# Order of the steps in a first block's attention: values behind the scores, reciprocals turned at a step's end, results and reciprocals' rows first in VectorE's step

## The chip, the cores and the metric

The kernel runs on one core of one Trainium2 chip. The metric is the device time of one execution in microseconds (us). The kernel before takes 3305.92 us, the median of 3 runs (3305.87 to 3307.49).

## What is computed

The program is two transformer blocks, one after the other. Only the first block's attention is touched by the change. Its inputs are 1024 tokens of width 1024; the attention has 8 heads of width 64:

```python
q = rms_norm(q.reshape(B, S, N_HEADS, HEAD_DIM), g_q[l]) * (HEAD_DIM ** -0.5)
k = rms_norm(k.reshape(B, S, N_HEADS, HEAD_DIM), g_k[l])
v = v.reshape(B, S, N_HEADS, HEAD_DIM)
y_attn = dilated_mixture(q, k, v).reshape(B, S, D_ATTN)
```

`dilated_mixture` takes three causal attentions (windows 128, 512 and 2048 at strides 1, 4 and 16) and weights them by their sums of exponentials. That equals one causal softmax over all keys in which a key has the logarithm of the number of branches that see it added to its score. The kernel computes this form: scores plus a table, minus the row's maximum, exponential, times the values, times the reciprocal of the row's sum. In the same stretch the kernel computes the rest of the input projection and a gated causal convolution of width 3.

## The kernel before

**Passes and steps.** Two heads are done at a time, so there are four passes (`pp` = 0 to 3). Queries come in tiles of 128 (t = 0 to 7), keys in chunks of up to 512 (`kc`). A tile has one chunk for t < 4 and two for t >= 4 (causal), so a pass has 12 steps: s = 0 to 3 are tiles 0 to 3; s = 4, 5 tile 4; s = 6, 7 tile 5; s = 8, 9 tile 6; s = 10, 11 tile 7. A step is numbered g = 12 * pp + s. Each engine has its own written-out loop over g (TensorE from L1803, VectorE from L1452, ScalarE from L1102), works through it strictly in its order, and waits on semaphores.

**Stages of a tile.** TensorE computes scores two steps ahead (`scores(g + 2)`, L1739). VectorE adds the table and takes the minimum of the negated scores (L1395, "DVE E<-PS,bias"). ScalarE takes the exponential of the whole row (L1057) once its last chunk is there, two passes of one head each, and sums it. TensorE turns (transposes) the exponentials, `turn_probs(g, a)` for head a (L645, `eye_sb,E`). VectorE copies head 0's turned block to SBUF (`take_probs`, L1406), ScalarE head 1's (L1069). TensorE multiplies them with the values (`values`, L1779) into bank 7, over a tile's one or two steps.

**The divisor.** `recip_rows` on VectorE takes the reciprocals of a tile's sums and spreads them over a row tile (L1415, L1419). `turn_recips` on TensorE turns that (L645, `eye_sb,r_rows`) into bank 7's second part. `spread_recips` on ScalarE copies it to `r_cols` (L1077). `result` on VectorE multiplies bank 7 by `r_cols` (L1435) and adds an older tile's squares, `add_attention` (L1426); the squares come from ScalarE's `square_result` (L1085).

**Waits that matter.** Line numbers are those of the kernel before.

```python
# values(g), TensorE
if kc == 0:
    pe.wait_ge(S["a1_rb"], n + 1)        # ScalarE's spread_recips of this tile
pe.wait_ge(S["a1_pt_d"], g + 1)          # VectorE's copy
pe.wait_ge(S["a1_pt_a"], g + 1)          # ScalarE's copy
# scores(g), TensorE
if g:
    pe.wait_ge(S["a1_max"], 2 * g)       # VectorE has read scores(g - 1)
# scores(g), VectorE, first chunk of a tile, head a: the row buffer must have been turned
dve.wait_ge(S["a1_t"], 2 * before + a + 1)
```

**Woven work.** Between these TensorE runs 24-matmul units of the input projection (`unit`, L1702), each in two parts. Each step has one, except s = 6, 7 of pass 0 and s >= 6 of pass 3. In steps s = 0, 4 and 6 ("late") the first part stands behind `turn_probs(g, 0)`, in the others it stands first in the step. In passes 0 to 2 the steps s = 3 and 5 end in `head_sums` (L1717), the sums for the norm of the next pass's keys and queries. VectorE copies those (`take_sums`, L1333), ScalarE takes roots (`root_halves`, L1014, with a table load), VectorE takes reciprocals (L1341, 3.3 us each) and multiplies (L1343). GpSimd splits the projection's weights (L679, L681).

Of the kernel before, what the change touches and what calls it, by code (L numbers as in the profile page):

```python
# [21 lines left out]
NT = T1 // P  # L22
# [166 lines left out]
def build(nc, A, out):  # L189

    ctx = ExitStack()
    with ctx:
# [499 lines left out]
        chunks = [(t, kc) for t in range(NT) for kc in range(t // 4 + 1)]  # L692

        NS = len(chunks)
        last_chunk = {t: chunks.index((t, t // 4)) for t in range(NT)}
# [9 lines left out]
        def woven_unit(pp, s):  # L705

            if pp + 1 == DCT:
                return ("ucb"[s // 2], pp, s % 2) if s < 6 else None
            if s in (6, 7) and pp == 0:
                return None  # L710
            return ("kqvucb"[s // 2], pp + 1 if s < 6 else pp, s % 2)
# [135 lines left out]
        with nc.Block() as block:  # L847
# [116 lines left out]
            def _(act):  # L964
# [106 lines left out]
                def spread_recips(n):  # L1071

                    t = n % NT
                    act.wait_ge(S["a1_rt"], n + 1)
                    if n >= 2:
                        act.wait_ge(S["a1_y"], n - 1)
                    act.activation(r_cols[t % 2][:, :], bank(7, P, P), ACT.Copy).then_inc(S["a1_rb"], 1)  # L1077
# [24 lines left out]
                for g in range(DCT * NS):  # L1102
                    pp, s = divmod(g, NS)
                    woven = woven_unit(pp, s)
                    if pp + 1 < DCT:
                        if s in (9, 10):
                            first_tap(pp, s - 9)
                        if s == 11:
                            square_conv(pp, 0)
                    else:  # L1110
                        if s in (3, 4):
                            first_tap(pp, s - 3)
                        if s in (5, 6):
                            square_conv(pp, s - 5)
                    if pp and s == 0:
                        square_conv(pp - 1, 1)
                        take_turned(pp)
                    if g >= 2 and (g - 2) % NS in last_chunk.values():
                        square_result(NT * ((g - 2) // NS) + chunks[(g - 2) % NS][0])
                    if g and chunks[(g - 1) % NS][1] == 0:  # L1120
                        spread_recips(NT * ((g - 1) // NS) + chunks[(g - 1) % NS][0])
                    if woven and woven[0] not in "cb":
                        take_unit(*woven)
                    take_probs(g)
                    if g + 2 < DCT * NS and (g + 2) % NS in last_chunk.values():
                        for a in range(2):
                            exp(NT * ((g + 2) // NS) + chunks[(g + 2) % NS][0], a)
                    if pp + 1 < DCT and s in (3, 5):
                        root_halves("k" if s == 3 else "q", pp + 1, 2)
                    if pp + 1 == DCT and s == 7:  # L1130
                        act.wait_ge(S["cn_sum"], 1)
                        act.activation(rs[:, 0:NT], bank(2, NT), ACT.Sqrt, scale=1.0 / DC, bias=eps[:, :]).then_inc(S["cn_sd"], 1)
                    if pp + 1 == DCT and s in (10, 11):
                        for i in range(2 * (s - 10), 2 * (s - 10) + 2):
                            act.wait_ge(S["cn_n"], i + 1)
                            act.activation(u_hi[:, i, :], convT[:, i, :], ACT.Copy).then_inc(S["cn_hi"], 1)
# [154 lines left out]
            def _(dve):  # L1291
# [106 lines left out]
                def take_probs(g):  # L1398

                    s = g % NS  # L1400
                    t, kc = chunks[s]
                    n = min(t + 1 - 4 * kc, 4)
                    dve.wait_ge(S["a1_t"], 2 * g + 1)
                    if g >= 2:
                        dve.wait_ge(S["a1_o"], g - 1)
                    dve.tensor_copy(PT1[2 * g % 4][:, 0:n, :], bank(4 + 2 * g % 3, n * P).rearrange("p (j n) -> p j n", n=P)).then_inc(S["a1_pt_d"], 1)  # L1406

                def recip_rows(g):

                    pp, s = divmod(g, NS)  # L1410
                    t = chunks[s][0]
                    n = NT * pp + t
                    x = 2 * (t % 2)
                    dve.wait_ge(S["a1_e"], 2 * n + 2)
                    dve.reciprocal(small[:, 16 + x:18 + x], small[:, 4 + x:6 + x]).then_inc(S["a1_rd"], 1)  # L1415
                    dve.wait_ge(S["a1_rd"], n + 1)
                    if n >= 2:
                        dve.wait_ge(S["a1_rt"], n - 1)
                    dve.tensor_copy(r_rows[t % 2].rearrange("p (a n) -> p a n", n=HD), small[:, 16 + x:18 + x].unsqueeze(2).broadcast_to([P, 2, HD])).then_inc(S["a1_rl"], 1)  # L1419
# [31 lines left out]
                scores(1)  # L1451
                for g in range(DCT * NS):  # L1452
                    pp, s = divmod(g, NS)
                    take_probs(g)
                    if g + 2 < DCT * NS:
                        scores(g + 2)
                    if chunks[s][1] == 0:
                        recip_rows(g)
                    if g and (g - 1) % NS in last_chunk.values():
                        result(g - 1)  # L1460
                    if pp + 1 < DCT:
                        if s in (3, 5):
                            take_sums("k" if s == 3 else "q", pp + 1)
                        if s in (4, 5):
                            norm_half("k", pp + 1, s - 4)
                        if s in (6, 7):
                            norm_half("q", pp + 1, s - 6)
                        if s in (8, 9):
                            gate(pp, s - 8)
                        if s in (9, 10):  # L1470
                            taps(pp, s - 9)
                        if s in (10, 11):
                            convolved(pp, s - 10)
                        if pp and s in (0, 1):
                            add_conv(pp - 1, s)
                    else:
                        if s in (0, 1):
                            add_conv(pp - 1, s)
                        if s in (2, 3):
                            gate(pp, s - 2)  # L1480
                        if s in (3, 4):
                            taps(pp, s - 3)
                        if s in (4, 5):
                            convolved(pp, s - 4)
                        if s == 6:
                            for half in range(2):
                                add_conv(pp, half)
                        if s == 8:
                            conv_recip()
                        if s in (9, 10):  # L1490
                            for i in range(2 * (s - 9), 2 * (s - 9) + 2):
                                conv_normed(i)
# [170 lines left out]
            def _(pe):  # L1663
# [139 lines left out]
                for g in range(DCT * NS):  # L1803
                    pp, s = divmod(g, NS)
                    woven = woven_unit(pp, s)
                    late = s in (0, 4, 6)
                    if woven and not late:
                        unit(*woven, 0)
                    if g + 2 < DCT * NS:
                        scores(g + 2)  # L1810
                    if s == 0 and g:
                        values(g - 1)
                        turn_values(pp)
                    turn_probs(g, 0)
                    if g and chunks[(g - 1) % NS][1] == 0:
                        turn_recips(g - 1)
                    if woven and late:
                        unit(*woven, 0)
                    if woven:
                        unit(*woven, 1)  # L1820
                    turn_probs(g, 1)
                    if s:
                        values(g - 1)
                    if pp + 1 < DCT and s in (3, 5):
                        head_sums("k" if s == 3 else "q", pp + 1, 2)
                    if pp + 1 == DCT and s == 7:
                        pe.wait_ge(S["mix_acc"], 2 * DCT + 1)
                        token_sums(conv_acc, 1, 2).then_inc(S["cn_sum"], 1)
                    if pp + 1 == DCT and s == 8:
                        pe.wait_ge(S["cn_r"], 1)  # L1830
                        spread(rs[:, 16:32], 1, 2).then_inc(S["cn_sum"], 1)
# [1813 lines left out]
```

## Time and profile before

| what | us |
| --- | --- |
| median of 3 runs | 3305.92 |
| the profiled execution | 3307.93 |
| its span, first to last instruction | 3306.1 |
| TensorE busy, share of the span | 3206.6, 97% |
| TensorE's weight loads | 2859.4, 86% |
| VectorE busy | 1625.8, 49% |
| ScalarE busy | 1121.4, 34% |
| GpSimd busy | 993.9, 30% |
| mean granted TensorE clock, share of full | 0.985 |

In the table of busy time by stretch a row holds: from and to, the stretch's length, the busy us (and instructions) of TensorE, its weight loads, VectorE, ScalarE and GpSimd, the granted TensorE clock (1.00 is 2.4 GHz, 0.50 is 1.2 GHz), the DMA engines' busy share, GB/s.

Times in the rows below are us from the span's start. In a timeline a row is a run of like instructions on one engine: its start, its length, and in square brackets the engine's idle time before it and who ended that. PE is TensorE, PEld its weight loads, DVE VectorE, ACT ScalarE, POOL GpSimd. A matmul's end is modelled, and matmuls overlap: the time that a group takes from its engine is read from its start to the start of what follows.

### The profile page before, as it was taken

To read this page: it belongs to the slowest core of one execution; us is meant where nothing else is said; L and a number is where in the kernel's file an instruction comes from. 1 tells how busy PE (TensorE), PEld (TensorE's weight loads), DVE (VectorE), ACT (ScalarE), POOL (GpSimd) and SP (SyncE) were. 2 spreads that over 40 slices of the span, in tenths; PEclk is the share of its full clock that TensorE was granted. 3 is DMA by queue.
4 is the path that set the end of the run, shared out by engine and by line. 5 is a ranking of instruction groups with operands and counts; after the bars stand their busy time and mean duration, and the time that the engine had idled before them with its cause. 6 is when DMAs were issued, how large, how long until landed. Compare 5 with 4: busy or idle time off the path is not lost.

```text
span 3306.1 us, 52336 instructions
## 1 busy us (share of the span) xinstructions
PE 3206.6 (97%) x20620; PEld 2859.4 (86%) x20620; DVE 1625.8 (49%) x2700; ACT 1121.4 (34%) x2097; POOL 993.9 (30%) x688
## 2 busy tenths in 40 slices
PE   8999999999999999999999999999999999799997
PEld 6677768788888888999999899999999999799997
DVE  5554556755554545666666633155455043522223
ACT  3433333333322213555555531155455110300002
POOL 3112224787773333222222132200100222122222
PEclk9999999999999999999999999999999999799998
DMA  4000012122224112000000012100000221478888
GB/s 159 26 33 33 33 64 102 64 77 77 77 91 197 50 45 97 20 20 21 26 20 20 14 46 84 65 27 28 25 22 20 90 90 51 180 249 314 309 312 292
DMA packets 80582, 294.98 MB, mean 89 GB/s; under 512 B 11298, under 2 KB 16226, under 8 KB 77200
## 3 DMA queue, kind: packets, MB, share of 16 engines
q1 hardware_dynamic: 67296, 243.92, 20.3%
q0 software_dynamic: 6160, 18.63, 2.3%
q10 hardware_dynamic: 6944, 29.90, 2.3%
q8 instruction: 127, 2.08, 0.3%
q14 instruction: 55, 0.45, 0.0%
HBM read 239.39 MB, written 47.70 MB: 87 GB/s over the span
## 4 chain that ended last, share of the span: by engine, by line
PE 56%; DVE 2%; ACT 1%; issue 1%; DMA 0%; POOL 0%; SPq 0%; POOLq 0%; ACTq 0%; DVEq 0%
PE PS L657 14%; PE PS L3083 7%; PE PS L3536 7%; PE PS L645 5%; PE PS L3147 4%; PE PS L3566 4%; PE PS L3299 4%; PE PS L3114 3%; PE PS L3368 3%; PE PS L3333 3%; PE PS L3148 0%; PE PS L3096 0%; PE PS L3314 0%; PE PS L3369 0%; DVE affT L2936 0%
## 5 line engine op out<-in xcount | busy, mean ns | idle before, releaser
L679 POOL CAST w_hi<-ring 128x1024 fp32r<-128x1024 f32 x130 | 135.4, 1042 | 1563.5 <-PE PS L657 406.4
L681 POOL TENSOR_TENSOR w_lo<-ring,w_hi 128x1024 fp32r<-128x1024 f32 x130 | 332.6, 2558 | 10.4
L2214 ACT ACTIVATE EA<-EA,small_sb 128x1040 f32<-128x1040 f32 x144 | 166.6, 1157 | 186.3 <-DVE small_sb L2632 186.3
L2632 DVE CUSTOM_DVE_ANT_0 EA<-PS,biasH,low_a 128x1024 f32<-128x1024 f32 x128 | 163.6, 1278 | 57.8 <-PE PS L3114 57.8
L3083 PE MATMUL PS<-u_hi,w_hi 128*128 128x348 f32 x504 | 173.5, 344 | 0.0
L3083 PE MATMUL PS<-u_lo,w_hi 128*128 128x348 f32 x504 | 162.1, 322 | 0.0
L3083 PE MATMUL PS<-u_hi,w_lo 128*128 128x348 f32 x504 | 161.8, 321 | 0.0
L1610 DVE TENSOR_TENSOR hid_lo<-hid,hid_hi 128x1024 fp32r<-128x1024 f32 x44 | 91.9, 2128 | 118.7 <-ACT hid_hi L1252 118.7
L1702 PE MATMUL PS<-u_hi,w_hi 128*128 128x512 f32 x352 | 147.2, 418 | 3.0 <-POOL w_lo L681 2.3
L1899 PE MATMUL PS<-t_hi,slot_hi 128*128 128x512 f32 x352 | 138.7, 394 | 5.6 <-DVE t_lo L1511 4.0
L3147 PE MATMUL PS<-Va,PTa 128*128 128x128 f32 (+1 forms) x1152 | 139.9, 275 | 0.0
L1702 PE MATMUL PS<-u_lo,w_hi 128*128 128x512 f32 x352 | 139.3, 396 | 0.0
L1899 PE MATMUL PS<-t_hi,slot_lo 128*128 128x512 f32 x352 | 138.5, 394 | 0.0
L1702 PE MATMUL PS<-u_hi,w_lo 128*128 128x512 f32 x352 | 138.5, 394 | 0.0
L1899 PE MATMUL PS<-t_lo,slot_hi 128*128 128x512 f32 x352 | 138.1, 392 | 0.0
L3147 PEld LDWEIGHTS PS<-Va,PTa 128*128 128x128 f32 (+1 forms) x1152 | 133.7, 181 | 3.1 <-issue 1.7
L3368 PE MATMUL PS<-PTb,Vb 128*128 128x128 f32 (+1 forms) x1056 | 129.4, 276 | 5.5 <-DVE obT L2794 5.5
L2779 DVE CUSTOM_DVE_ANT_0 EB<-PS,zero_sb,rq 128x1044 f32<-128x1044 f32 (+1 forms) x66 | 86.1, 1304 | 91.7 <-PE PS L3333 48.4
L3368 PEld LDWEIGHTS PS<-PTb,Vb 128*128 128x128 f32 x1056 | 124.5, 192 | 6.8 <-issue 6.7
L657 PE MATMUL PS<-u_hi,w_hi 128*128 128x348 f32 (+1 forms) x528 | 124.0, 338 | 4.7 <-POOL u_lo L608 1.9
L2648 DVE SCALAR_TENSOR_TENSOR EA<-EA,small_sb,EA 128x1040 f32<-128x1040 f32 (+1 forms) x72 | 127.0, 1764 | 2.6
L3536 PE MATMUL PS<-xsT,w_gate_sb 128*128 128x130 f32 x1024 | 125.1, 275 | 0.9 <-DVE xsT L2973 0.9
(489 smaller groups left out, 8323.8 us busy)
## 6 DMA issues: line engine op xcount, KB each, us to landing
ring<-in_stream SPq DMA_DIRECT2D x130, 512.0 KB, 3.3
w_gate_sb<-in_w_gate SPq DMA_DIRECT2D x64, 512.0 KB, 7.3
w_up_sb<-in_w_up SPq DMA_DIRECT2D x64, 512.0 KB, 7.3
w_down_sb<-in_w_down SPq DMA_DIRECT2D x64, 512.0 KB, 5.8
gu_raw<-in_gate_up SPq DMA_DIRECT2D x22, 1024.0 KB, 5.4
hid_keep<-hid_out SPq DMA_DIRECT2D x17, 512.0 KB, 2.9
hid<-hid_keep ACTq DMA_DIRECT2D x15, 512.0 KB, 16.2
x_keep<-xT ACTq DMA_DIRECT2D x1, 4176.0 KB, 14.7
```

Source lines behind the costliest of these rows:

```text
L645: return nc.tensor.transpose(out, in_, eye[0:k, 0:k])
L657: last = mm(bank(to_bank, width), w[j][:, c, :], src[:, c, b * width:(b + 1) * width], start=(c == 0 and k == 0), stop=(c == KD - 1 and k ...
L679: pool.tensor_copy(w_hi[j][:, :, :], w_raw[j][:, :, :]).then_inc(S["w_rounded"], 1)
L681: pool.tensor_tensor(w_lo[j][:, :, :], w_raw[j][:, :, :], w_hi[j][:, :, :], ALU.subtract).then_inc(S["w_split"], 1)
L1702: last = mm(bank(2 + half), w[n % 2][:, d, :], src[:, d, half * BANK:(half + 1) * BANK], start=(d == 0 and k == 0), stop=(d == KD - 1 and ...
L1899: last = mm(product_bank(i, s), slots[s][w][:, c, :], operands[s][src][:, c, :], start=(c == 0 and k == 0), stop=(c == HALF - 1 and k == 2))
L2214: act.activation(e[0:m, :], e[0:m, :], ACT.Exp, scale=-1.0, bias=small[0:m, 8 + 2 * par + k:9 + 2 * par + k], accum_out=small[0:m, 12 + 2 ...
L2632: dve.tensor_tensor_reduce(e[0:m, 0:T1], wide(2 * k, T1, m), bias, -1.0, low_a[0:m, t, k:k + 1], ALU.add, ALU.min, low).then_inc(S["aa_max ...
L3083: last = mm(bank(WEAVE, CH), w[slot][:, d, :], src[:, d, columns_of(c)], start=(d == 0 and k == 0), stop=(d == KD - 1 and k == 2))
L3147: mm(bank(7, P, 0, m), PTa[par][:, j, 0:m], Va[:, j, :], start=(j == 0), stop=False)
L3368: mm(bank(7, m), Vb[:, i, :], PTb[s % 2][:, i, 0:m], start=(i == 0), stop=False)
L3536: last = mm(bank(b + 2 * (j % 2), CAP), w[:, j, c, :], xsT[:, c, :], start=(c == 0), stop=(c == KD - 1))
```

## The change

It reorders three lists and changes no instruction and no wait.

On TensorE, `values(g - 1)` comes right behind `scores(g + 2)` in every step, ahead of the step's turning of probabilities; before, it ended the step (except for s = 0, where it stood there already). `turn_recips` of a tile comes at the end of its own first step; before, it came after `turn_probs(g, 0)` of the next step.

On VectorE, `result(g - 1)` and `recip_rows(g)` come first in the step, ahead of `take_probs(g)` and `scores(g + 2)`; before, they came behind these, the rows first.

On ScalarE, `spread_recips` comes first in the step, ahead of the convolution's taps, the values' copies and `square_result`.

```diff
@@ ScalarE, from L1102
                     woven = woven_unit(pp, s)
+                    if g and chunks[(g - 1) % NS][1] == 0:
+                        spread_recips(NT * ((g - 1) // NS) + chunks[(g - 1) % NS][0])
...
                     if g >= 2 and (g - 2) % NS in last_chunk.values():
                         square_result(NT * ((g - 2) // NS) + chunks[(g - 2) % NS][0])
-                    if g and chunks[(g - 1) % NS][1] == 0:
-                        spread_recips(NT * ((g - 1) // NS) + chunks[(g - 1) % NS][0])
@@ VectorE, from L1452
                     pp, s = divmod(g, NS)
+                    if g and (g - 1) % NS in last_chunk.values():
+                        result(g - 1)
+                    if chunks[s][1] == 0:
+                        recip_rows(g)
                     take_probs(g)
                     if g + 2 < DCT * NS:
                         scores(g + 2)
-                    if chunks[s][1] == 0:
-                        recip_rows(g)
-                    if g and (g - 1) % NS in last_chunk.values():
-                        result(g - 1)
@@ TensorE, from L1803
                     if g + 2 < DCT * NS:
                         scores(g + 2)
+                    if g:
+                        values(g - 1)
                     if s == 0 and g:
-                        values(g - 1)
                         turn_values(pp)
                     turn_probs(g, 0)
-                    if g and chunks[(g - 1) % NS][1] == 0:
-                        turn_recips(g - 1)
                     if woven and late:
                         unit(*woven, 0)
                     if woven:
                         unit(*woven, 1)
                     turn_probs(g, 1)
-                    if s:
-                        values(g - 1)
+                    if chunks[s][1] == 0:
+                        turn_recips(g)
```

## Rows read from the trace of the kernel before

**Rows 1.** Busy time by stretch (columns above): the four passes.

```profile
76.00:474.00 398.00, 384.64 (x2174) 276.63 (x2173) 217.72 (x453) 155.77 (x335) 82.35 (x46) 0.98 0.09 30
```

**Rows 2.** Timeline, pass 1, from the end of step 3 into step 4.

```profile
214.44 0.88 PE L1779 MATMUL PS<-PT,V 128*64 128x128 f32 x12
215.24 1.98 PE L1717 MATMUL PS<-sq,block_sb 128*128 128x512 f32 x4
...
217.16 1.13 PE L1739 MATMUL PS<-kT,qT 64*128 64x512 f32 x4
...
217.40 1.28 ACT L1014 ACT_TABLE_LOAD   x1
...
218.22 0.66 PE L645 MATMUL PS<-eye_sb,E 128*128 128x128 f32 x4
218.70 1.34 ACT L1014 ACTIVATE sd<-sd,eps_sb 128x512 f32<-128x512 f32 x2
...
219.94 0.30 ACT L1085 ACTIVATE y_sq<-yT 128x128 f32<-128x128 f32 x1
```

**Rows 3.** Timeline, pass 3: turned reciprocals, and values that wait for their copy.

```profile
456.33 0.27 PE L645 MATMUL PS<-eye_sb,r_rows 128*128 128x128 f32 x1
...
456.44 0.49 PE L645 MATMUL PS<-eye_sb,E 128*128 128x128 f32 x3
...
456.64 0.28 ACT L1077 ACTIVATE r_cols<-PS 128x128 f32<-128x128 f32 x1 [2.79 <-PE PS L645]
...
456.97 0.14 PEld L1779 LDWEIGHTS PS<-PT,V 128*64 128x64 f32 x2 [0.28 <-ACT r_cols L1077]
```

**Rows 4.** Timeline, pass 3, step 3 into step 4, where there are no sums.

```profile
424.00 0.66 PE L645 MATMUL PS<-eye_sb,E 128*128 128x128 f32 x4
424.26 0.19 ACT L1057 ACTIVATION_READ_ACCUMULATOR E<-E,small_sb 128x1 f32 x1
```

**Rows 5.** Timeline, end of pass 0: step 11 into step 0.

```profile
180.96 1.09 PE L1779 MATMUL PS<-PT,V 128*64 128x128 f32 x16
...
181.56 0.08 DVE L1395 DVE_READ_ACCUMULATOR2_ANT small_sb<- 128x1 f32 x1
...
181.98 0.92 PE L1739 MATMUL PS<-kT,qT 64*128 64x384 f32 x4
```

**Rows 6.** Timeline, pass 0, steps 5 to 7: what stands ahead of scores(9).

```profile
141.93 0.69 DVE L1406 COPY PT<-PS 128x512 f32<-128x512 f32 x1
...
143.75 0.16 DVE L1415 RECIPROCAL small_sb<-small_sb 128x2 f32<-128x2 f32 x1
143.89 1.65 PE L1739 MATMUL PS<-kT,qT 64*128 64x384 f32 x4 [4.81 <-DVE small_sb L1395]
...
144.49 3.35 DVE L1341 RECIPROCAL sq<-sq 128x512 f32<-128x512 f32 x1
```

**Rows 7.** Timeline: three waits of TensorE, elsewhere in the kernel.

```profile
28.00 0.52 PE L1789 MATMUL PS<-u_hi,w_hi 128*128 128x512 f32 x1 [2.72 <-POOL w_lo L681]
...
1867.45 1.42 PE L645 MATMUL PS<-eye_sb,vTa 128*128 128x128 f32 x8 [1.95 <-ACT PTa L2227]
...
453.87 1.09 PE L645 MATMUL PS<-eye_sb,rs 128*128 128x128 f32 x8 [1.51 <-DVE rs L1441]
```

**Rows 8.** Granted clock behind these three waits (columns above).

```profile
28.00:31.00 3.00, 3.00 (x8) 2.37 (x9) 3.00 (x2) 1.06 (x1) 3.00 (x2) 0.55 1.12 419
31.00:34.00 3.00, 3.00 (x13) 2.41 (x12) 3.00 (x4) 1.34 (x2) 2.59 (x1) 0.88 0.68 217
...
1868.00:1871.00 3.00, 3.00 (x15) 2.28 (x15) 0.11 (x2) 1.43 (x3) 0.00 (x0) 0.51 0.02 5
...
455.00:458.00 3.00, 2.96 (x27) 1.79 (x27) 1.47 (x4) 1.29 (x3) 0.00 (x0) 1.00 0.00 0
```

**Rows 9.** Timeline, pass 3, steps 10 and 11.

```profile
460.07 0.66 PE L645 MATMUL PS<-eye_sb,E 128*128 128x128 f32 x4 [2.00 <-ACT E L1057]
...
469.06 1.09 PE L1779 MATMUL PS<-PT,V 128*64 128x128 f32 x16 [1.06 <-DVE PT L1406]
```

## The prediction

> **What bounds the kernel now.** I read the page first, then busy time by stretch, TensorE's waits, and the timeline of every pass. TensorE is busy 97% of the span, and in the four passes 384.64 of 398 us [rows 1]. The timeline shows it packed from unit to unit, and it waits in few places: 4.81 us in pass 0 at s = 7 [rows 6], and 2.00 and 1.06 us near the end of pass 3 [rows 9]; all its idle time there is 398 - 384.64 = 13.4 us. So there is little to win, and every new wait of TensorE goes straight into the time. The question is therefore: where does the new order make TensorE reach an instruction before its data are there?
>
> **The change part by part.** No instruction is added or removed, so the sum is one of waits. The moved order has one weak property: in steps s = 0, 4, 6 nothing but `scores(g + 2)` stands between the end of the last step and `values(g - 1)`. Before, a whole step lay between.
>
> *Step 4 of passes 0 to 2.* `values(3)` opens a tile, so it waits for `spread_recips(3)`. That stands first in ScalarE's step 4, but still behind all of ScalarE's step 3: the copy of head 1's probabilities, two exponentials, a table load and two roots for the next pass's keys. In pass 1 the load starts at 217.40, the roots at 218.70, and ScalarE is free at 219.94 [rows 2]. None of this moves, as ScalarE works here from the end of the unit without a pause and the roots' sums are there by then. A copy of reciprocals and TensorE's start behind it take 456.97 - 456.64 = 0.33 [rows 3]. So `values(3)` can start at 220.27. TensorE reached the point behind `scores(6)` at 218.22; without `values(2)`, which took 215.24 - 214.44 = 0.80 there [rows 2], and with a turn of reciprocals, 0.11 [rows 3], it is there at 217.53. The wait is 220.27 - 217.53 = 2.7 us. Passes 0 and 2 repeat the pattern with the same spacings to 0.1, so these rows stand for three. Three times 2.7: **8.1 us**. Before, this cost nothing, since a unit of 5.6 us lay over it.
>
> The load's price can be set otherwise. In these rows the roots start 0.02 us behind the load's end, so the switch costs 1.3. The Trainium skill (ScalarE: Activation LUTs, What ACT_TABLE_LOAD costs) adds a drain of 1.38 us to each switch; by that the waits would be 3 * 1.38 = 4.1 us longer in all and the forecast 3328. The trace shows no such pause here.
>
> *Step 4 of pass 3.* No sums and roots here. The second exponential's sum is read at 424.26 + 0.19, less 0.10 for the overlap of neighbours on ScalarE (218.70 + 1.34 against 219.94 [rows 2]): 424.35. With copy and start that is 424.35 + 0.33 = 424.7 [rows 3, 4]; TensorE is there at 424.00 - 0.80 + 0.11 = 423.3 [rows 2 to 4]: **1.4 us**.
>
> *Step 0 of passes 1 to 3.* `scores(g + 2)` needs VectorE to have read the scores before; for a tile's first chunk that waits in turn for head 1's turning, the last work of step 11. VectorE's last read of those scores starts at 181.56 [rows 5]. Such a read and VectorE's next instruction start together, and TensorE starts 0.14 later (143.75 to 143.89 [rows 6]), so here at 181.70. Before, `values(10)` filled the gap from 180.96 to 181.98 [rows 5]. It is gone from there, so TensorE waits from 180.96 to 181.70, 0.7 us; three times: **2.1 us**.
>
> *Pass 0, s = 7.* `scores(9)` waits for VectorE's `scores(8)`, which stands behind reciprocals started by `head_sums` of step 5. `values(4)`, 1.02 us [the same form in rows 5], now stands ahead of those sums, so it does not shorten the wait but adds to the time from the sums on in full. `recip_rows` and `result` with its addition, 144.49 - 143.75 = 0.74 us [rows 6], now stand ahead of `take_probs(6)`; but before, TensorE also waited until 143.89, with the sums 1.02 later. Counted from the unit's end in step 5: VectorE 1.02 earlier, then 0.74 later, so `scores(9)` comes 0.28 nearer, and the moved values cost 1.02: **+0.7 us**.
>
> *End of pass 3.* Here are no units. `values(4)` again falls ahead of a wait on VectorE (+1.0), since `recip_rows(6)` now waits for both exponentials before VectorE may copy and read scores. Later `values(9)` fills 0.8 of the 2.00 us wait and `values(11)` no longer waits 1.06 [rows 9], but ScalarE's rounding of the convolution stands ahead of the copy for `values(10)`. Followed through step by step I get **+0.5 us**, with ends of -3 and +3, since each chain could win or lose about what rows 9 hold, and one fall of the clock may come or go.
>
> Steps 1 and 2 have exponentials ahead of the copy too, but a unit's first half (2.8 us) over them: some 1 us is left. In the other steps more is left. VectorE's `result` waits in the same place as `take_probs` did, and delays it by 0.7 at most, under a unit. GpSimd, SyncE and all DMAs keep their places. Sum of waits: 8.1 + 1.4 + 2.1 + 0.7 + 0.5 = 12.8 us.
>
> *The clock.* After a wait of 2.72 us the granted clock was 0.55 and 0.88 in the next two 3 us: 3 * 0.45 + 3 * 0.12 = 1.7 us of full-speed work lost. After 1.95 us it was 0.51; after 1.51 us it stayed 1.00 [rows 7, 8]. These are the levels of 1.2 and 2.4 GHz. TensorE is packed behind each new wait of 2.7 us, so I count 1.7 us for each: **5.1 us**, with ends of 0 and 5.1. The waits of 0.7 and 1.4 us cost none.
>
> Total 12.8 + 5.1 = 17.9 us. The profiled execution took 3307.93 (span 3306.1, 1.8 around it), 2.0 above the median; it would become 3325.8. On the median: 3305.9 + 17.9 = 3324 us. Later stages are not expected to absorb this: their loads and weight splits are paced by TensorE's own progress.
>
> **The rivals.**
> - *Waits, but no falls of the clock*: 3305.9 + 12.8 = 3319 (22%). For it: the waits are short, and one of them could be split. Against: rows 7 and 8.
> - *The wait in step 4 is not there*, because the copy is in time: 3.3 us are left, 3309 (8%). Against it speaks ScalarE's strict order.
> - *Faster: values as filler.* TensorE's old waits in steps without units (4.81, 2.00, 1.06) are filled by values that are ready earlier, and VectorE's earlier results bring its reciprocals forward. If 4.81 lost half and the last two went, with the two clock falls around them, that is 2.4 + 3.1 + 3.4 = 9 us: 3297 (4%). It decides only if the gain exceeds what step 4 loses, so step 4's waits would have to stay under 1 us each as well. Against: the long wait hangs on `head_sums`, not on results.
> - *More waits*: the slack of 1 us in steps 1 and 2 is used up too, because VectorE's addition now stands in front and met GpSimd's weight split; six waits of 1 us and two more falls, 3333 (11%).
> - The forecast: 3324, by itself 3320 to 3328 (55%).
>
> **How the numbers follow.** A measurement tells 0.2% (6.6 us) from no change. Faster by that takes the fourth case: 0.04. Within it: the case of 3309, 0.08. The rest is slower: 0.88. The range runs from 3309.5 to 3331, which leaves out the faster case, part of the 3309 one, and the larger part of the last: about 2 in 10.
>
> **What would show it.** In the new profile: three waits of TensorE at L1779 of about 2.7 us for ScalarE's r_cols, one of 1.4; three of 0.7 at L1739 for VectorE; granted clock near 0.5 behind the long ones; waits at s = 7 of pass 0 of 5.5; some 18 us more in the four passes and nothing elsewhere. It is wrong if the copy of tile 3 is waited for less, if the clock stays up, or if the stages behind take the delay back.

## The result and the profile after

The changed kernel takes 3323.35 us (median of 5 runs, 3319.1 to 3324.87), the kernel before 3305.87 (5 runs, 3304.08 to 3307.49). The ratio is 1.005, with a 95% interval of 1.0036 to 1.0064: slower by some 17.5 us, where 18 were forecast. The profiled execution took 3324.87, its span is 3323.1, 17.0 more than before.

Line numbers up to L1800 are those of before. The waits of TensorE in the stretch 76 to 494 come first (engine, line, waited for: total us, times, longest):

```profile
PE PS L1779 <- ACT r_cols L1077: 12.0, 6, 2.7
PE PS L1739 <- DVE small_sb L1395: 6.2, 6, 1.5
PE PS L645 <- DVE r_rows L1419: 4.5, 2, 3.3
```

A wait for the copied reciprocals, absent before, leads the list. The timeline of TensorE shows where (start, length, group, idle time before it):

```profile
120.85 1.09 PE L1779 MATMUL PS<-PT,V 128*64 128x128 f32 x16 [2.66 <-ACT r_cols L1077]
...
331.39 1.95 PE L1779 MATMUL PS<-PT,V 128*64 128x128 f32 x16 [2.66 <-ACT r_cols L1077]
...
184.25 0.92 PE L1739 MATMUL PS<-kT,qT 64*128 64x384 f32 x4 [0.68 <-DVE small_sb L1395]
...
435.56 1.09 PE L1779 MATMUL PS<-PT,V 128*64 128x128 f32 x16 [1.30 <-ACT r_cols L1077]
...
479.35 1.98 PE L1779 MATMUL PS<-PT,V 128*64 128x128 f32 x16 [2.53 <-ACT r_cols L1077]
```

These are `values(3)` in step 4 of passes 0 and 2, the scores at step 0 of pass 1, and in pass 3 `values(3)` and, in step 11, `values(10)`. The last one is as long as those of step 4 and was not in the forecast's list. The same 16 matmuls take 1.09 us behind the wait of pass 0 and 1.95 behind that of pass 2: there the granted clock had fallen. In pass 1 the stretch that [rows 2] shows of before looks like this, all engines:

```profile
219.17 1.13 PE L1739 MATMUL PS<-kT,qT 64*128 64x512 f32 x4
...
220.12 1.28 ACT L1014 ACT_TABLE_LOAD   x1
...
221.41 1.33 ACT L1014 ACTIVATE sd<-sd,eps_sb 128x512 f32<-128x512 f32 x2
222.65 0.26 ACT L1077 ACTIVATE r_cols<-PS 128x128 f32<-128x128 f32 x1
...
222.96 1.97 PE L1779 MATMUL PS<-PT,V 128*64 128x128 f32 x16 [2.66 <-ACT r_cols L1077]
```

The copy follows the roots directly; before, a square stood between them (219.94 in [rows 2]). TensorE now stands in front of it. The price by pass is in the busy time by stretch, cut where TensorE starts to turn a pass's values (and, for the last, at the last wait behind the attention). The columns are stretch, length, busy time of the engines, granted clock, DMA share, GB/s. Before:

```profile
82.09:183.85 101.76, 95.62 (x538) 67.56 (x537) 53.43 (x117) 41.85 (x93) 20.23 (x12) 0.97 0.08 27
183.85:287.70 103.85, 103.62 (x579) 74.79 (x577) 57.19 (x114) 39.84 (x86) 20.89 (x13) 1.00 0.09 31
287.70:391.54 103.84, 103.61 (x578) 74.76 (x576) 57.05 (x114) 39.85 (x86) 20.85 (x13) 1.00 0.09 31
391.54:486.83 95.29, 87.94 (x538) 65.67 (x536) 49.77 (x110) 35.69 (x72) 20.25 (x12) 0.96 0.18 67
```

And after:

```profile
81.44:186.12 104.68, 95.15 (x538) 67.54 (x537) 51.55 (x117) 40.62 (x93) 19.93 (x12) 0.97 0.08 26
186.12:294.55 108.43, 104.86 (x578) 76.61 (x577) 53.81 (x114) 38.51 (x86) 21.16 (x13) 0.97 0.09 30
294.55:401.77 107.22, 103.65 (x579) 75.74 (x577) 55.94 (x114) 38.51 (x86) 20.85 (x13) 0.98 0.09 30
401.77:503.34 101.57, 89.36 (x538) 67.55 (x537) 48.21 (x110) 34.53 (x72) 21.04 (x12) 0.93 0.17 63
```

The passes cost 2.9, 4.6, 3.4 and 6.3 us more, 17.2 together. The start is 0.65 earlier, and everything behind the passes takes 0.5 longer. So the loss lies in the four passes, but not shared out as forecast, which was 5.8, 5.1, 5.1 and 1.9: less in the first three, more in the last.

### The profile page after: what moved, and what is told of

Same layout as the page of the kernel before. It is cut to its first block, busy times and chain, and to the rows that moved or that the text cites. A ratio compares the mean times of both kernels' runs of the same rounds, so it can differ in the third digit from the quotient of the medians.

```text
span 3323.1 us, 52336 instructions
## 1 busy us (share of the span) xinstructions
PE 3207.4 (97%) x20620; PEld 2862.3 (86%) x20620; DVE 1617.7 (49%) x2700; ACT 1116.8 (34%) x2097; POOL 995.4 (30%) x688
## 4 chain that ended last, share of the span: by engine, by line
PE 56%; DVE 2%; ACT 1%; issue 1%; DMA 0%; POOL 0%; SPq 0%; POOLq 0%; ACTq 0%; DVEq 0%
PE PS L657 14%; PE PS L3082 7%; PE PS L3535 7%; PE PS L645 5%; PE PS L3146 4%; PE PS L3565 4%; PE PS L3298 4%; PE PS L3113 3%; PE PS L3367 3%; PE PS L3332 3%; PE PS L3147 0%; PE PS L3095 0%; PE PS L3313 0%; PE PS L3368 0%; DVE affT L2935 0%
```

## The experiments

Each was timed together with the kernel before on the same chip, where that kernel's median was 3305.4 to 3306.1. The changed kernel was not timed beside them, and its own times spread over 5.8 us, so a difference of two or three us from its 3323.35 tells nothing.

**The copy of reciprocals ahead of ScalarE's exponentials.**

```diff
-                    if g and chunks[(g - 1) % NS][1] == 0:
-                        spread_recips(NT * ((g - 1) // NS) + chunks[(g - 1) % NS][0])
...
                     take_probs(g)
+                    if chunks[s][1] == 0:
+                        spread_recips(NT * pp + chunks[s][0])
```

> The changed kernel, but ScalarE's spread_recips(g) stands right behind its take_probs(g), ahead of the exponentials and the roots of the same step; nothing else moved. Theory of the prediction (values(3) waits for ScalarE's queue): the waits of TensorE at L1779 for r_cols (12.0 us in six places in the changed kernel's profile) go, and with them most of the clock's falls behind them (some 5 us): 3323 - 17 = 3306 us, 3303 to 3309. Rival (the new place of values costs by itself, through more switches between kinds of matmul or bank 7): at least 10 us of the 17.5 stay, 3316 us or more.

Measured: 3309.28 us (11 runs), ratio 1.0011 (1.0002 to 1.002), 3.7 above the kernel before and just outside the expected 3303 to 3309. Fourteen of the 17.5 us are gone, so ScalarE's queue is the main cause. In the timeline the copy now lies at 215.84, ahead of the exponentials, the load and the roots:

```profile
215.84 0.29 ACT L1077 ACTIVATE r_cols<-PS 128x128 f32<-128x128 f32 x1
216.00 0.85 ACT L1057 ACTIVATE E<-E,small_sb 128x640 f32<-128x640 f32 x1
...
217.71 1.09 PE L1779 MATMUL PS<-PT,V 128*64 128x128 f32 x16
```

Its passes show something that I had not counted:

```profile
183.60:286.48 102.88, 101.97 (x578) 74.33 (x576) 53.78 (x114) 38.51 (x86) 21.15 (x13) 1.00 0.09 31
...
389.37:488.33 98.96, 89.57 (x539) 67.22 (x537) 48.96 (x110) 34.53 (x72) 21.05 (x12) 0.93 0.18 64
```

Pass 1 is 0.97 us shorter than before although it has a wait of 0.68 more: the new order by itself saves 1.65 us a pass. The last stretch keeps 3.7 us of loss.

**Step 4 undone.** `values(3)` at the step's end again, all else as changed.

```diff
-                    if g:
+                    if g and s != 4:
                         values(g - 1)
...
                     turn_probs(g, 1)
+                    if s == 4:
+                        values(g - 1)
```

> The changed kernel, but in steps s = 4 alone values(3) stands at the step's end again. Theory: the three waits of 2.66 us and the one of 1.30 in the changed kernel's profile go, and the falls of the clock behind two of them (3.1 and 1.7 us): 3323 - 9.3 - 4.8 = 3309 us, 3307 to 3312. The three waits of 0.68 at step 0 and the end of pass 3 stay. Rival (cost spread over all steps): one step of twelve undone brings 1.5 us, 3322.

Measured: 3315.93 us (6 runs), ratio 1.0032 (1.0019 to 1.0044). It misses the expected 3309. The waits for r_cols in step 4 are gone, but four new ones of 1.0 us are there, of `turn_recips(4)` for VectorE's r_rows. VectorE's list has `result(3)` ahead of `recip_rows(4)`, so the rows come only after the values, now late. These waits are 4 of the 7 us by which the expectation was missed; the other 3 are not accounted for. The parts of the change depend on each other: one cannot be undone alone.

**VectorE's list in the old order.**

```diff
-                    if g and (g - 1) % NS in last_chunk.values():
-                        result(g - 1)
-                    if chunks[s][1] == 0:
-                        recip_rows(g)
                     take_probs(g)
                     if g + 2 < DCT * NS:
                         scores(g + 2)
+                    if chunks[s][1] == 0:
+                        recip_rows(g)
+                    if g and (g - 1) % NS in last_chunk.values():
+                        result(g - 1)
```

> The changed kernel with VectorE's list in the old order (take_probs, scores, recip_rows, result). Theory: turn_recips(g), now at the end of its own step, waits in steps 0 to 2 of each pass for VectorE to finish head 1's scores, which wait for the turning just before (0.6 us), and the reciprocals' rows (0.4): 12 times 1.0 us, so 3335 us, 3331 to 3345. If VectorE's part of the change does nothing for TensorE: 3323. If VectorE's addition in front of its queue is what costs: below 3320.

Measured: 3343.61 us (4 runs), ratio 1.0114 (1.0099 to 1.013), at the upper end of what was expected. TensorE's waits in 76 to 515:

```profile
PE PS L645 <- DVE yT L1435: 25.8, 14, 5.0
PE PS L1779 <- ACT r_cols L1077: 12.4, 6, 2.7
```

The turn of reciprocals waits for `result` too, not for the rows alone, mostly 1.57 us at a time instead of the 1.0 that I had worked out. With values and reciprocals moved on TensorE, VectorE's part of the change is worth 20 us.

**The wait filled with matmuls**, 20 calls and then 11.

```diff
+                    if s == 4 and pp + 1 < DCT:
+                        pe.wait_ge(S["a1_pt_a"], (2 * g - 3) // 2 + 1)
+                        keep_warm(4 + 2 * g % 3, 20)      # 11 in the second version
                     if g:
                         values(g - 1)
```

> The changed kernel with 20 small matmuls (ones by identity, 128 columns, results thrown away) between scores(6) and values(3) in the steps s = 4 of passes 0 to 2: some 2.3 us of work inside a wait of 2.66. Theory of the clock's falls: the wait for r_cols shrinks to under 0.7 us, the end of values(3) does not move, and the granted clock stays at 1.00 behind it: 3323 - 4.8 = 3318 to 3319 us. Rival (falls cost nothing, as the waits alone make up the 17.5 us): 3323, unchanged within 1.5.

Measured: 3326.89 us (5 runs), ratio 1.006 (1.0046 to 1.0073), not the expected 3318 to 3319. My filling was mis-sized: a call is two instructions, and 20 calls took 4.73 us, not 2.3:

```profile
221.66 4.73 PE L591 MATMUL PS<-eye_sb,ones_sb 128*128 128x128 f32 x40
```

> As the fill before it, but 11 small matmuls instead of 20. Twenty took some 4.7 us, 2.0 more than the wait of 2.66, which put TensorE's work itself on the path. Eleven should take 2.6. If the granted clock's falls cost what they last (3.1 us in pass 1, 1.7 in pass 2 of the changed kernel's profile), a pass takes 105.4 us instead of 108.4 and 107.2, and the kernel 3320.8 (the fill before, less three times 2.04), 3318 to 3322. If a fall costs nothing, passes stay as long as in the changed kernel, 3323.

Measured: 3322.11 us (5 runs), ratio 1.0045 (1.0031 to 1.0058). As a whole it cannot be told from the changed kernel, and misses the expected 3318 to 3322 by a hair. The passes tell it:

```profile
82.35:186.90 104.55, 97.68 (x560) 69.93 (x559) 51.53 (x117) 40.59 (x93) 19.92 (x12) 0.97 0.08 26
186.90:292.51 105.61, 104.69 (x601) 76.86 (x599) 53.69 (x114) 38.47 (x86) 21.13 (x13) 1.00 0.09 31
292.51:398.13 105.62, 104.70 (x601) 76.86 (x599) 55.80 (x114) 38.47 (x86) 20.82 (x13) 1.00 0.09 31
```

The wait is full, the clock stays at 1.00, and passes 1 and 2 take 105.6 instead of 108.43 and 107.22. A fall of the clock had cost 2.8 and 1.6 us there. Pass 0, which has no fall at its wait in the changed kernel's profile, stays as it was (104.55 against 104.68). The profiled execution, 3325.15, does not show the gain as a whole: it took 3.1 us more behind the passes than that of the changed kernel.

**A dose for ScalarE's queue**, in the changed kernel and in the one before.

```diff
                     if pp + 1 < DCT and s in (3, 5):
                         root_halves("k" if s == 3 else "q", pp + 1, 2)
+                    if pp + 1 < DCT and s == 3:
+                        for j in range(2):
+                            act.activation(sq[0][:, 0:T1], sq[0][:, 0:T1], ACT.Copy).then_inc(S["dose"], 1)
+                            act.wait_ge(S["dose"], 2 * pp + j + 1)
```

> The changed kernel with two more instructions on ScalarE in step 3 of passes 0 to 2, behind the roots: 1024-column copies of spent squares onto themselves, some 2.3 us in all. Theory (ScalarE's queue ahead of r_cols is what values(3) waits for): each wait of 2.66 becomes some 5.0, 3323 + 6.9 = 3330 us, up to 3334 with more falls of the clock. Rival (the wait has another cause, as VectorE or the sums): 3323.

> The kernel before with the same two instructions of ScalarE at the same place. Theory: values(3) stands a unit later there, so the 2.3 us are covered in all three passes: 3305.7 us, within 1.5. Rival (ScalarE is on the path in both orders): 3309 to 3313.

Measured: 3330.8 us after the change (5 runs), ratio 1.0072 (1.0058 to 1.0085), and 3306.37 before it (11 runs), ratio 0.9999 (0.999 to 1.0008). The dose took 2.14 us on ScalarE (first row, of the kernel before with it), and in the changed kernel the wait of 2.66 became 4.84 in each of the three passes (second row, of pass 1; L1783 there is `values`):

```profile
219.44 2.14 ACT L1132 ACTIVATE sq<-sq 128x1024 f32<-128x1024 f32 x2
```

```profile
229.73 1.98 PE L1783 MATMUL PS<-PT,V 128*64 128x128 f32 x16 [4.84 <-ACT r_cols L1077]
```

The same work on the same engine is free in one order and paid in full in the other. That settles the cause of the waits at step 4.

**ScalarE's list in the old order**, all else as changed: `spread_recips` behind `square_result`.

> The changed kernel with spread_recips at its old place in ScalarE's list, behind the taps, the values' copies and square_result. Theory (everything ahead of r_cols on ScalarE now lies on TensorE's path in steps 4 and 11): the waits at step 4 grow by a square, 0.2 us, in passes 0 to 2 and by a tap and a square, 1 us, in pass 3; values(10) at step 11 waits some 0.9 us in passes 0 to 2 for the convolution's square ahead of the copy: 4.3 us more than the changed kernel, 3327.7 us, 3325 to 3330. If ScalarE's part of the change does nothing: 3323.

Measured: 3323.98 us (5 runs), ratio 1.0055 (1.0041 to 1.0069). It is the changed kernel's time, below the expected 3325 to 3330; as a whole it cannot be told from the case that ScalarE's part of the change does nothing. Its waits at step 4 are 2.86 us and in pass 3 2.11, longer by the expected 0.2 and nearly the expected 1. The wait at step 11 is missing: VectorE now ends the convolution earlier, so ScalarE's square no longer has to wait for it. And no clock fell in passes 1 and 2, while the last stretch is 5.9 us longer than in the changed kernel:

```profile
185.01:290.84 105.83, 102.06 (x579) 74.35 (x577) 53.72 (x114) 38.49 (x86) 21.14 (x13) 1.00 0.09 31
...
396.66:504.15 107.49, 93.72 (x539) 70.25 (x537) 49.34 (x110) 34.52 (x72) 21.00 (x12) 0.89 0.16 59
```

So a wait of nearly 3 us does not always bring a fall, and what passes 1 and 2 were spared came back in the last one, where the clock was 0.89: the four passes together took 423.8 us, the changed kernel's 421.9. Pass 1 also agrees with the filled waits: 105.61 there, 105.83 here with a wait 0.2 longer.

**A mixed order.** New order up to step 3 of pass 3 with the early copy, the old order on all three engines from step 4 of pass 3 on. The first version also turned the values ahead of the scores at step 0, the second did not:

```diff
+        SWITCH = 3 * NS + 4
...
+                    if s == 0 and g:                      # first version only
+                        turn_values(pp)
                     if g + 2 < DCT * NS:
                         scores(g + 2)
+                    if g and (g < SWITCH or s == 0):
+                        values(g - 1)
```

> New order up to step 3 of pass 3 with spread_recips right behind take_probs, at step 0 the values' turning ahead of the scores (work for the wait of 0.68 us), and from step 4 of pass 3 on the order of before on all three engines. Theory (the change costs only through its three kinds of wait, and its joints between kinds of matmul are some 1.6 us a pass cheaper): passes 0 to 2 gain 0.2 + 1.0 + 1.0 against before, step 0 another 2.0, the end of pass 3 costs nothing: 3305.7 - 4.5 = 3301 us, 3299 to 3304. Rival (the gain of a pass is chance of the clock's phase or of TensorE's reordering): 3306 or more.

> The mixed kernel with the values' turning behind the values at step 0, as in the changed kernel. Passes 1 and 2 should take 102.9 us, as in the kernel with spread_recips early, against 103.6 in the mixed one, with a wait of 0.68 at step 0 in place of 0.93 and 0.59. 3306 - 3.5 = 3302.5 us. If the waits at step 0 do not count: 3303, as the mixed one.

Measured: 3303.06 us (11 runs), ratio 0.9991 (0.9982 to 1.0), and 3302.76 (11 runs), ratio 0.9993 (0.9984 to 1.0002). Both agree with what was expected (3299 to 3304, and 3302.5); each is 3 us below the kernel before, which is at the edge of what the interval can tell. The first should have been the faster one, at 3301. Its turning of values met another wait:

```profile
181.08 0.63 PE L645 MATMUL PS<-eye_sb,acc 128*128 128x128 f32 x4 [0.93 <-DVE convT L1373]
```

The bank that it writes was still being read by VectorE's convolution.

**Values as filler.** The second mixed order, with two groups put where TensorE would wait.

```diff
-                    if g and (g < SWITCH or s == 0):
+                    if g and (g < SWITCH or s == 0) and s != 11 and g != 5:
                         values(g - 1)
...
-                    if g >= SWITCH:
+                    if g >= SWITCH or s == 11:
                         values(g - 1)
...
                         head_sums("k" if s == 3 else "q", pp + 1, 2)
+                    if g == 5:
+                        values(4)
```

> The mixed kernel without the values' turning ahead of the scores at step 0 (that ran into VectorE's convolution, 0.93 us), and with values put where TensorE waits: values(10) at the end of step 11, over the wait of 0.68 us for VectorE at step 0, and values(4) of pass 0 behind the sums of step 5, over the wait for VectorE's reciprocals. Theory (a group of values is worth its length only where TensorE would wait): each of passes 1 and 2 takes 102.3 us instead of 103.85 before, pass 0 some 1.8 less than before, the end of pass 3 as before: 3306 - 5.4 = 3300.6 us, 3299 to 3303. Rival: no gain over the mixed kernel, 3303 or more.

Measured: 3297.9 us (11 runs, 3293.97 to 3302.53), ratio 0.9979 (0.997 to 0.9988). That is below the expected 3299 to 3303. It beats both kernels, by 8 us the one before:

```profile
78.94:178.57 99.63, 94.10 (x539) 67.01 (x537) 51.60 (x117) 40.59 (x93) 20.20 (x12) 0.98 0.08 27
178.57:280.71 102.14, 101.91 (x579) 74.34 (x577) 53.65 (x114) 38.47 (x86) 21.13 (x13) 1.00 0.09 32
280.71:382.85 102.14, 101.91 (x579) 74.33 (x577) 55.77 (x114) 38.48 (x86) 20.82 (x13) 1.00 0.09 32
```

Passes 1 and 2 have no wait that the kernel before did not have, and are 1.7 us shorter: that is the saving of the order itself, without anything beside it. Pass 0 is 2.1 shorter. With the last stretch, 94.63 against 95.29, the passes save 6.2 us; the other 2 of the 8 are not accounted for. (The profiled execution, 3293.97, was the fastest of the eleven, and 3.2 us of its lead lie ahead of the passes, where no version changes anything.)

## Why the prediction was right, and where it was not

The time (3324 against 3323.35) and the main mechanism, waits of TensorE for ScalarE's queue in step 4, were right. That the total came so near is in part luck: the end of pass 3 cost some 5 us more than its term, and a saving of some 5 us in the other three passes, which the sum did not have, took that back.

*Step 4 of passes 0 to 2*, 3 times 2.7: measured 2.66 each. The early copy took the waits away, the dose lengthened them by its own 2.2. Right, cause and size.

*Step 4 of pass 3*, 1.4: measured 1.30. *Step 0*, 3 times 0.7: measured 0.68 each. Both right. *The table load*: the roots start at 221.41, 0.01 behind the load's end, again without the drain that the Trainium skill (ScalarE: Activation LUTs, What ACT_TABLE_LOAD costs) adds; by an estimate with that figure the waits would have been 4.0.

*Pass 0, s = 7*: 5.5 forecast. The two waits there sum to 3.28 + 1.34 = 4.62, plus the turn between them and 0.23 ahead of them, against 4.81 before in one piece:

```profile
144.17 0.47 PE L645 MATMUL PS<-eye_sb,r_rows 128*128 128x128 f32 x1 [3.28 <-DVE r_rows L1419]
145.99 1.65 PE L1739 MATMUL PS<-kT,qT 64*128 64x384 f32 x4 [1.34 <-DVE small_sb L1395]
```

The step is as described: `values(4)` had moved ahead of the sums. From the end of step 5's unit to the end of scores(9) it is 11.6 us (135.96 to 147.57) against 12.05 before (133.42 to 145.47), where the 1.03 of `values(4)` were part of it: 0.6 more, 0.7 forecast. Putting `values(4)` back over the wait was part of what made the last version faster.

*The clock*, 1.7 for each of three waits: in the profile 0, 2.8 and 1.6, 4.4 in all against 5.1, as the filled version shows. The sum was near by luck. A fall that lasts past the wait cost up to 2.8, and some waits brought none: the version with ScalarE's old list had waits of 2.86 and no fall in passes 0 to 2, but one in pass 3 behind a wait of 2.11. [Rows 8] are true, but I took one clear case from each side as a rule. The Trainium skill (TensorE: Matmul & The Clock Gate, What's actually happening) calls the number of matmuls at the lower clock at a kernel's start run-variable. No run here counts those, but behind the waits of these traces it varies likewise, and the changed kernel's times spread over 5.8 us: 3319.1 at a mean clock of 0.985, 3324.87 at 0.983.

*A term that I missed: the joints.* The prediction took it that the order of the groups costs nothing by itself. The same step of pass 1 (s = 1) shows otherwise, from one `scores` to the next. It has the same instructions in both kernels, except that the one turn of reciprocals belongs to another tile. In the kernel before:

```profile
193.89 1.13 PE L1739 MATMUL PS<-kT,qT 64*128 64x512 f32 x4
194.95 0.44 PE L645 MATMUL PS<-eye_sb,E 128*128 128x128 f32 x2
195.22 0.27 PE L645 MATMUL PS<-eye_sb,r_rows 128*128 128x128 f32 x1
198.13 0.38 PE L645 MATMUL PS<-eye_sb,E 128*128 128x128 f32 x2
198.44 0.44 PE L1779 MATMUL PS<-PT,V 128*64 128x128 f32 x4
201.78 1.13 PE L1739 MATMUL PS<-kT,qT 64*128 64x512 f32 x4
```

And in the changed one:

```profile
196.27 1.13 PE L1739 MATMUL PS<-kT,qT 64*128 64x512 f32 x4
197.33 0.44 PE L1779 MATMUL PS<-PT,V 128*64 128x128 f32 x4
197.70 0.44 PE L645 MATMUL PS<-eye_sb,E 128*128 128x128 f32 x2
200.77 0.38 PE L645 MATMUL PS<-eye_sb,E 128*128 128x128 f32 x2
200.99 0.27 PE L645 MATMUL PS<-eye_sb,r_rows 128*128 128x128 f32 x1
203.99 1.13 PE L1739 MATMUL PS<-kT,qT 64*128 64x512 f32 x4
```

It is 201.78 - 193.89 = 7.89 against 203.99 - 196.27 = 7.72, with no idle time in either. Part of it is seen in the starts. Before, head 1's two turns took 0.31 with the values behind them; after, they took 0.22, and the reciprocals' turn behind them 0.02: 0.07 less. Head 0's turns with the reciprocals' turn behind took 0.30 before (194.95 to 195.25, where the unit starts), and without it 0.20 after: 0.10 less. In the filled version eleven of pass 1's twelve steps are shorter than before, by 0.02 to 0.32, which makes up the 1.7 us a pass. Why a joint, the change from one kind of matmul to another, costs what it does is open.

*The end of pass 3*, +0.5 forecast. The last stretch lost 6.3, of which 1.3 is step 4's wait: 5.0 is left, or some 6 with the joints' saving added back. This is the term that was mis-sized most. Of the 6.3, TensorE's idle time is 4.9 (12.21 against 7.35 us) and its busy time 1.4. Half of the new idle time is one wait, of `values(10)` for its copy of reciprocals: 2.53 us, as long as those of step 4 and of the same kind. On ScalarE the rounding of the convolution stands ahead of that copy:

```profile
477.14 1.99 ACT L1136 ACTIVATE u_hi<-convT 128x1024 fp32r<-128x1024 f32 x2
...
479.03 0.27 ACT L1077 ACTIVATE r_cols<-PS 128x128 f32<-128x128 f32 x1
```

The prediction names this rounding, but gives it no price of its own, and lets it vanish in the +0.5. With the copy early that wait is 0.64. The mean clock in the stretch fell from 0.96 of 95.29 us to 0.93 of 101.57, which is 7.1 - 3.8 = 3.3 us of full-speed work more; how much of that lay over waits anyway is open. An addition on VectorE took 1.7 us more than most others:

```profile
452.70 1.94 DVE L1426 TENSOR_TENSOR attn_acc<-attn_acc,y_sq 128x128 f32<-128x128 f32 x1
```

GpSimd's subtraction for the weights ran at the same time:

```profile
452.12 2.37 POOL L681 TENSOR_TENSOR w_lo<-ring,w_hi 128x1024 fp32r<-128x1024 f32 x1
```

The subtraction ends at 454.49, and the addition just behind it, 1.94 us instead of 0.28. By the Trainium skill (SBUF — State Buffer, SBUF: two separate sides) a VectorE operation with two SBUF inputs and a GpSimd one lock a shared pair of ports against each other, for a whole instruction; these rows agree. Before, additions stood at the end of VectorE's step. They met such subtractions there too, and it cost nothing, as in the step of 7.89 us above, in which TensorE never waits:

```profile
199.85 2.31 DVE L1426 TENSOR_TENSOR attn_acc<-attn_acc,y_sq 128x128 f32<-128x128 f32 x1
```

The change put the addition ahead of the rows, the copy and the scores that TensorE waits for: behind it TensorE waits 1.24 us for VectorE's r_rows at 455.03 and 1.49 for the scores at 456.85, where before there was one wait of 1.20. I had named this for steps 1 and 2 and not looked for it here. Giving the last part its old order brought the stretch from 98.96 us, with the early copy, to 95.57 in the second mixed version, near the 95.29 of before. That puts back all three engines' lists at once, so the addition's own share was not measured.

*The rivals.* The waits without falls (3319), their absence (3309) and the gain from filling (3297) did not happen to this order. Of the case of more waits (3333) there is a part: none over 0.2 us came in steps 1 and 2, but the clash with GpSimd's split that it named came at the end of pass 3. The last has a true core: values as filler do pay once the copy is early and each group is put where TensorE waits, as the filled version shows.

## What to carry to other kernels

When a consumer is moved up in an in-order list, count everything that its producer's engine has queued ahead of the producing instruction, and not only how long that instruction takes; here a copy of 0.3 us was worth 14 us, and moving it up within ScalarE's list gave them back. Work with slack paid as filler where it was put over the waits that the timeline showed. A list order that is right in the steady part of a pipeline can be wrong in its last steps, where the cover has run out.

## What the runs showed that was not expected

The order of groups costs by itself: the same step with its groups in another order took 7.72 instead of 7.89 us, and a pass got 1.7 us shorter without a wait less. The clock's falls are not tied to the length of a wait alone: of six waits of 2.66 to 2.86 us (three in the changed kernel, three in the one with ScalarE's old list) four brought no fall, and the two others cost 1.6 and 2.8 us. An addition of 128 columns on VectorE took 0.28 us, or 1.94 and 2.31 while GpSimd was splitting weights.
